# Token norm of a transformer trunk: squares on ScalarE and TensorE instead of GpSimd, one token buffer, a larger weight ring

### What does this kernel compute?

```python
def rms_norm(x, g):                      # x: 256 tokens x 4096
    return x * rsqrt(mean(x * x, axis=-1) + EPS) * g

def hybrid_layer(x, ...):
    h = rms_norm(x, norm_g)
    proj = h @ w_in                      # 4096 x (4*2048 + 6*512 + 48 + 2*4096), float32
    pool_u, pool_z, q, nsa_z, kc, vc, ks, vs, kw, vw, nsa_g, merge_g = split(proj)
    pool_out = pool_mixer(pool_u, pool_w, pool_scale) * silu(pool_z)
    ...                                  # q, k per-head norms; compressed, selected, window attention
    nsa_out = o * silu(nsa_z)
    gm = sigmoid(merge_g + merge_bias)
    y = gm[0] * (pool_out @ w_pool_up) + gm[1] * (nsa_out @ w_nsa_up)
    return x + y @ w_out
```

### Which lines change?

The eight pieces of x are squared by ScalarE, one after every third chunk from chunk 7 on, into two buffers that lie where the merge gates are kept later. TensorE multiplies a 128 x 128 matrix of ones with each (two fp32 matmuls of 512 columns for one piece), and all 16 add up in one PSUM bank, which then holds, in every partition, the sums for 2 x 256 tokens (even and odd rows of a piece). VectorE masks that bank with the identity and with the folding matrix and reduces it, so that each token's sum lands in its partition, both in the order of all 256 tokens and in the doubled order of the 64 own ones; GpSimd takes the power -0.5 of all three columns at once. The matmul that doubled the factors and its part of the table go. The token-major buffer is one instead of two, so that a block leaves PSUM only once the block before is turned. The ring of raw weights has 12288 columns (48 KB) instead of 10240.

```diff
@@ -172,7 +171,7 @@
     return places, np.maximum.accumulate(free).tolist()
 
 
-RAW_COLS, HI_COLS = 10240, 6144
+RAW_COLS, HI_COLS = 12288, 6144
 RAW_AT, RAW_FREE = ring([k.width for k in CHUNKS], RAW_COLS)
 HI_AT, HI_FREE = ring([k.width if k.kind != "compress" else 0 for k in CHUNKS], HI_COLS)
 assert all(c - free < LANDED for c, free in enumerate(RAW_FREE))
@@ trunk, buffers @@
-    gate = sized("gate", [P, 2, KT, OWN])
-    tok_at = region(4 * 2 * WIDTH)
-    tok = view("tok", tok_at, [P, 2, WIDTH])
-    x_sq = view("x_sq", tok_at, [P, XK * T])
-    x_sum = view("x_sum", tok_at + 4096, [P, XK * T])
+    gate_at = region(4 * 2 * KT * OWN)
+    gate = view("gate", gate_at, [P, 2, KT, OWN])
+    x_sq = view("x_sq", gate_at, [P, 2, XK * T])
+    tok = sized("tok", [P, WIDTH])
-    ones = sized("ones", [P, 1])
+    ones = sized("ones", [P, P])
     neg_half = sized("neg_half", [P, 1])
-    row_ms = sized("row_ms", [P, TT])
-    rstd = sized("rstd", [P, TT])
-    rstd2 = sized("rstd2", [P, 1])
+    row_ms = sized("row_ms", [P, TT + 1])
+    row_rs = sized("row_rs", [P, TT + 1])
+    rstd, rstd2 = row_rs[:, 0:TT], row_rs[:, TT:TT + 1]
@@ gpsimd @@
-            for i in range(X_PIECES):
-                pool.wait_ge(x_landed[i], 16)
-                piece = x[:, i * XK:(i + 1) * XK, :].rearrange("p k t -> p (k t)")
-                if i == 0:
-                    g.tensor_tensor(x_sum[:], piece, piece, ALU.mult).then_inc(sum_done, 1)
-                else:
-                    pool.wait_ge(sum_done, i)
-                    g.tensor_tensor(x_sq[:], piece, piece, ALU.mult).then_inc(sq_done, 1)
-                    pool.wait_ge(sq_done, i)
-                    g.tensor_tensor(x_sum[:], x_sum[:], x_sq[:], ALU.add).then_inc(sum_done, 1)
             pool.wait_ge(const_set, 2)
             pool.wait_ge(ms_done, 1)
-            power(rstd[:], row_ms[:]).then_inc(rstd_done, 1)
+            power(row_rs[:], row_ms[:]).then_inc(rstd_done, 1)
@@ scalar @@
+            def square_x(i):
+                if i >= 2:
+                    se.wait_ge(ss_psum, i - 1)
+                a.activation(x_sq[:, i % 2, :], x[:, i * XK:(i + 1) * XK, :].rearrange("p k t -> p (k t)"),
+                             ACT.Square).then_inc(sq_done, 1)
+
             def leave(b):
                 se.wait_ge(weights_free, END[b] + 1)
-                if b >= 2:
-                    se.wait_ge(block_turned, b - 1)
+                if b:
+                    se.wait_ge(block_turned, b)
                 src = ps[:, PAIR_OF[b] * NH, :]
                 if b in B_US:
                     a.activation(u[:, B_US.index(b), 0:BANK], src[0:NEAR], ACT.Copy, scale=rstd[0:NEAR, 0:1]).then_inc(
                         left_first, 1)
                 elif unscaled(b):
-                    a.activation(tok[:, b % 2, 0:BANK], src, ACT.Copy).then_inc(left_first, 1)
+                    a.activation(tok[:, 0:BANK], src, ACT.Copy).then_inc(left_first, 1)
                     if b in ACT_LEAVES:
-                        a.activation(tok[:, b % 2, BANK:WIDTH], ps[:, PAIR_OF[b] * NH + 1, :], ACT.Copy).then_inc(
+                        a.activation(tok[:, BANK:WIDTH], ps[:, PAIR_OF[b] * NH + 1, :], ACT.Copy).then_inc(
                             left_second, 1)
                 else:
                     if b == 0:
-                        se.wait_ge(rstd2_done, 1)
-                    a.activation(tok[:, b % 2, 0:BANK], src, ACT.Copy, scale=rstd2[:]).then_inc(left_first, 1)
+                        se.wait_ge(rstd_done, 1)
+                    a.activation(tok[:, 0:BANK], src, ACT.Copy, scale=rstd2).then_inc(left_first, 1)
                     split_hi(c)
+                for i in range(X_PIECES):
+                    if c == SQ_AT + SQ_EVERY * i:
+                        square_x(i)
@@ vector, leave @@
-                if b >= 2:
-                    dve.wait_ge(block_turned, b - 1)
+                if b:
+                    dve.wait_ge(block_turned, b)
 ...
-                    v.tensor_copy(tok[:, b % 2, BANK:WIDTH], src).then_inc(left_second, 1)
+                    v.tensor_copy(tok[:, BANK:WIDTH], src).then_inc(left_second, 1)
                 else:
-                    v.tensor_scalar(tok[:, b % 2, BANK:WIDTH], src, rstd2[:], None, ALU.mult).then_inc(left_second, 1)
+                    if b == 0:
+                        dve.wait_ge(rstd_done, 1)
+                    v.tensor_scalar(tok[:, BANK:WIDTH], src, rstd2, None, ALU.mult).then_inc(left_second, 1)
@@ vector @@
+            def mean_squares():
+
+                dve.wait_ge(ss_psum, X_PIECES)
+                dve.wait_ge(tab_landed, 16)
+                token = tmp[:].rearrange("p (t h n) -> p t h n", t=TT, h=2)
+                for h in range(2):
+                    sums = ps[:, SIDE, h * T:(h + 1) * T]
+                    m = v.tensor_tensor(token[:, :, h, :], sums.rearrange("p (t n) -> p t n", t=TT),
+                                        ident.unsqueeze(1).to_broadcast([P, TT, P]), ALU.mult)
+                m.then_inc(ss_step, 1)
+                dve.wait_ge(ss_step, 1)
+                v.reduce_sum(row_ms[:, 0:TT], tmp[:].rearrange("p (t n) -> p t n", t=TT), AX.X).then_inc(ss_step, 1)
+                dve.wait_ge(ss_step, 2)
+                own = tmp[:, 0:2 * OWN].rearrange("p (h n) -> p h n", h=2)
+                for h in range(2):
+                    m = v.tensor_tensor(own[:, h, :], ps[:, SIDE, h * T + HALO:h * T + NEAR], fold[:, 0:OWN], ALU.mult)
+                m.then_inc(ss_step, 1)
+                dve.wait_ge(ss_step, 3)
+                v.reduce_sum(row_ms[:, TT:TT + 1], tmp[:, 0:2 * OWN], AX.X).then_inc(ss_step, 1)
+                dve.wait_ge(ss_step, 4)
+                mean_plus_eps(row_ms[:], row_ms[:], D).then_inc(ms_done, 1)
-                if c == SS_AT + 2:
-                    dve.wait_ge(ss_psum, 1)
-                    mean_plus_eps(row_ms[:], ps[:, SIDE, 0:2], D).then_inc(ms_done, 1)
-                if c == SS_AT + 5:
-                    dve.wait_ge(dup_psum, 1)
-                    v.tensor_copy(rstd2[:], ps[:, SIDE, 2:3]).then_inc(rstd2_done, 1)
+                if c == MS_AT:
+                    mean_squares()
@@ tensor @@
+            def sum_squares(i):
+
+                pe.wait_ge(sq_done, i + 1)
+                for n in range(XK // 2):
+                    m = mm(ps[:, SIDE, :], ones[:], x_sq[:, i % 2, n * BANK:(n + 1) * BANK], start=(i == 0 and n == 0),
+                           stop=(i == X_PIECES - 1 and n == XK // 2 - 1))
+                m.then_inc(ss_psum, 1)
 ...
                     else:
-                        m = mm(turned[:, i, :], tok[:, b % 2, i * P:(i + 1) * P], fold[:, 0:OWN], start=True, stop=True)
+                        m = mm(turned[:, i, :], tok[:, i * P:(i + 1) * P], fold[:, 0:OWN], start=True, stop=True)
@@ tensor, loop @@
-                if c == SS_AT:
-
-                    pe.wait_ge(sum_done, X_PIECES)
-                    for t in range(TT):
-                        for k in range(XK):
-                            m = mm(ps[:, SIDE, t:t + 1], x_sum[:, k * T + t * P:k * T + (t + 1) * P], ones[:],
-                                   start=(k == 0), stop=(k == XK - 1))
-                    m.then_inc(ss_psum, 1)
-                if c == SS_AT + 3:
-                    pe.wait_ge(rstd_done, 1)
-                    pe.wait_ge(tab_landed, 16)
-                    mm(ps[:, SIDE, 2:3], tab[:, C_DUP:C_DUP + P], rstd[:, 0:1], start=True, stop=True).then_inc(
-                        dup_psum, 1)
+                for i in range(X_PIECES):
+                    if c == SQ_AT + SQ_EVERY * i + 1:
+                        sum_squares(i)
```

More of the change, by code:

```diff
@@ L80 @@
 C_DISTC = C_DIST + T
-C_DUP = C_DISTC + NC
-C_SLOPE = C_DUP + P
+C_SLOPE = C_DISTC + NC
 C_PAIR = C_SLOPE + PAIRS
@@ L186 @@
 XK = KT // X_PIECES
-SS_AT = 25
+SQ_AT, SQ_EVERY = 7, 3
+MS_AT = SQ_AT + SQ_EVERY * (X_PIECES - 1) + 3
 K_SQ, K_SUM, K_NORM, K_TURN = 6, 8, 12, 14
@@ L313, in trunk @@
     const_set = sem("const_set")
-    sq_done, sum_done = sem("sq_done"), sem("sum_done")
-    ss_psum, ms_done, rstd_done, dup_psum, rstd2_done = (
-        sem(n) for n in ("ss_psum", "ms_done", "rstd_done", "dup_psum", "rstd2_done"))
+    sq_done, ss_psum, ss_step, ms_done, rstd_done = (
+        sem(n) for n in ("sq_done", "ss_psum", "ss_step", "ms_done", "rstd_done"))
     left_first, left_second = sem("left_first"), sem("left_second")
@@ L608, in _ @@
                     se.wait_ge(weights_free, GATE_AT + 1)
-                    se.wait_ge(rstd2_done, 1)
-                    a.activation(g_tok[:], ps[:, TURNED, 0:GATES], ACT.Copy, scale=rstd2[:]).then_inc(gate_tok, 1)
+                    se.wait_ge(rstd_done, 1)
+                    a.activation(g_tok[:], ps[:, TURNED, 0:GATES], ACT.Copy, scale=rstd2).then_inc(gate_tok, 1)
                 if c == GATE_AT + 16:
@@ L1058, in turn_last @@
                     for i in range(4):
```

(7 more changed lines are left out.)

### What did one profiled run look like?

How to read it: one execution, slowest core, us unless ns; L and a number is a source line. 1 busy time by engine, 2 the same in 40 slices (tenths; PEclk the granted TensorE clock), 3 DMA queues, 4 the chain that set the end, 5 groups by cost and what they waited for, 6 DMA issues and landing times.

```text
span 1377.2 us, 13554 instructions; the slowest of 8 cores (1354.2 to 1377.2 us)
## 1 busy us (share of the span) xinstructions
PE 1261.4 (92%) x4986; PEld 971.4 (71%) x4986; DVE 1061.5 (77%) x922; ACT 905.9 (66%) x905; POOL 48.9 (4%) x29
## 2 busy tenths in 40 slices
PE   3699999999999999999999999999897888888887
PEld 3587677878988888888878777766575655655554
DVE  6977787777477887877787877688788787788876
ACT  4556667666455766767676766677777667677665
POOL 6400000000000000000000000000000000000000
PEclk9799998888887888888888888888777788878787
DMA  8799999999999999999999999999999899999997
GB/s 272 228 296 319 334 326 330 329 332 330 328 288 320 322 333 316 330 313 329 326 329 308 310 316 324 334 295 322 337 302 328 286 332 334 324 324 336 330 325 249
DMA packets 105858, 435.41 MB, mean 316 GB/s; under 512 B 11760, under 2 KB 12224, under 8 KB 105792
## 3 DMA queue, kind: packets, MB, share of 16 engines
q1 hardware_dynamic: 105792, 434.55, 96.8%
HBM read 433.97 MB, written 0.52 MB: 315 GB/s over the span
## 4 chain that ended last, share of the span: by engine, by line
PE 53%; DMA 30%; DVE 10%; ACT 5%; issue 2%; SPq 0%; ACTq 0%; DVEq 0%
PE ps L1013 26%; DMA raw<-weights 25%; PE ps L1027 15%; DVE w_lo L662 7%; DMA raw<-w_out 5%; PE ps L1000 5%; ACT w_hi L461 5%; PE ps L1049 3%; DVE act L668 2%; PE ps L964 1%; PE ps L1185 1%; PE ps L1170 0%; PE ps L1046 0%; PE ps L1176 0%; DVE tok L682 0%
## 5 line engine op out<-in xcount | busy, mean ns | idle before, releaser
L662 DVE TENSOR_TENSOR w_lo<-raw,w_hi 128x1024 fp32r<-128x1024 f32 (+1 forms) x711 | 960.1, 1373 | 278.4 <-ACT w_hi L461 273.4
L461 ACT ACTIVATE w_hi<-raw 128x1024 fp32r<-128x1024 f32 (+1 forms) x711 | 825.4, 1175 | 402.6 <-DMA raw<-weights 271.8
L1013 PE MATMUL ps<-w_hi,act 128*128 128x512 f32 x896 | 326.8, 450 | 58.1 <-DVE w_lo L662 57.5
L1013 PE MATMUL ps<-w_lo,act 128*128 128x512 f32 x896 | 309.2, 430 | 0.0
L1013 PEld LDWEIGHTS ps<-w_hi,act 128*128 128x128 f32 x896 | 180.9, 216 | 125.2 <-DVE w_lo L662 82.3
L1027 PE MATMUL ps<-w_hi,act 128*128 128x512 f32 x768 | 266.4, 432 | 0.0
L1013 PEld LDWEIGHTS ps<-w_lo,act 128*128 128x128 f32 x896 | 193.0, 215 | 40.5
L1027 PEld LDWEIGHTS ps<-w_hi,act 128*128 128x128 f32 x768 | 164.9, 217 | 32.1
L1027 PE MATMUL ps<-w_lo,act 128*128 128x512 f32 x384 | 164.7, 429 | 0.0
L1027 PEld LDWEIGHTS ps<-w_lo,act 128*128 128x128 f32 x384 | 83.2, 217 | 16.7
L1000 PE MATMUL ps<-w_hi,act 128*80 128x512 f32 x256 | 80.9, 444 | 4.8 <-DVE w_lo L662 4.8
(11 more groups left out here) (161 smaller groups left out, 643.7 us busy)
## 6 DMA issues: line engine op xcount, KB each, us to landing
raw<-weights SPq DMA_DIRECT2D x448, 512.0 KB, 10.1
raw<-weights SPq DMA_DIRECT2D x176, 768.0 KB, 8.8
raw<-w_out SPq DMA_DIRECT2D x64, 512.0 KB, 11.9
raw<-weights SPq DMA_DIRECT2D x16, 792.0 KB, 9.3
raw<-weights SPq DMA_DIRECT2D x16, 536.0 KB, 7.6
x<-x_t SPq DMA_DIRECT2D x8, 512.0 KB, 9.9
res<-x_res SPq DMA_DIRECT2D x1, 512.0 KB, 12.9
tab<-table SPq DMA_DIRECT2D x1, 336.5 KB, 7.9
```

What stands on the lines that cost most here:

```text
L461: a.activation(w_hi[:, hi_place(c)], raw[:, raw_place(c)], ACT.Copy).then_inc(hi_done, 1)
L662: v.tensor_tensor(w_lo[:, raw_place(c)], raw[:, raw_place(c)], up(w_hi[:, hi_place(c)]), ALU.subtract).then_inc(split_done, 1)
L1013: m = mm(ps[:, bank + n, :], st, w[:, n * BANK:(n + 1) * BANK], start=(k.first and part == 0), stop=(k.last and part == 1))
```

### How fast was the old version?

| | before |
|---|---|
| profiled execution, time | 1379.04 us |
| span of the profiled core (3) | 1377.2 us |
| spans of cores 0 to 3, granted clock | 1369.3 to 1377.2 us, 0.811 to 0.827 |
| spans of cores 4 to 7, granted clock | 1354.2 to 1362.4 us, 0.976 to 0.982 |
| PE busy | 1261.4 us (92%) |
| DVE busy | 1061.5 us (77%) |
| ACT busy | 905.9 us (66%) |
| POOL busy | 48.9 us (4%) |
| DMA | 435.41 MB, mean 316 GB/s |
| PE busy from 200 to 400, 400 to 800 us | 98%, 99% |
| PE busy from 1000 to 1200 us | 85% |

### What was predicted before the run?

VectorE was taken to bound the start and the weight stream the rest. Minus 14 us (clash), plus 4 (matmuls), minus perhaps 3 (ring) made minus 13, a little more against the two-run median: 1363 us, range 1350 to 1376.

### What happened to the run time?

Faster: a run takes 1.3% less time than it did.

The changed kernel took 1350.06 us (median of 11 runs, 1347.06 to 1354.12), the kernel before 1367.92 us (median of 10). The ratio is 0.9874, 95% interval 0.9855 to 0.9893: 17 us faster, 1.3%. The two runs of before that stood at the prediction had a median of 1377.6, 10 us above that of all ten.

What follows compares the result with a forecast made beforehand.

Steps and rivals of the forecast that it cites:

- The start is bound by VectorE, which GpSimd slows; that is 14 us.: From 20 to 60 us: with GpSimd's squares gone VectorE runs at short durations, and the stream wins back 14 us.
- Sixteen matmuls cost 4 us net.: Chunks 8 to 29: sixteen fp32 matmuls of 1.22 us, 20 us in all; ring and later slack leave 4 us.
- The clash is the whole gain, and the deeper ring gives back perhaps 3 us.: Ending GpSimd's slowing of VectorE at the start gains 14 us; the larger ring gives perhaps 3 us in later dips.
- The single token buffer costs nothing.: One token buffer has no visible cost, as blocks end 16 or more chunks apart nearly everywhere.
- The way to the slower side: the added matmuls lower the clock and TensorE is the bound to the end.: The matmuls' 20 us are paid whole and little of the start's gain survives: 1384 us; no chance of its own given.

### Why the prediction came out as it did

The main cause of the measured 17 us (ratio 0.9874) is that the weight stream stalls less, for two reasons. First, GpSimd no longer works beside VectorE in the first 60 us. Put back into the changed kernel with nobody reading its results, GpSimd's work brought the ratio to before back to 0.998. Second, the ring is larger: on one chip, the norm's part of the change alone took 1340.1 us, the whole change 1331.0, and before 1350.9, so 10.8 us are the norm's and the ring gives 9.1 us more. How the gain is split depends on the order. With GpSimd's squares as before, the larger ring and the single token buffer alone brought a ratio of 0.9887 (0.9831 to 0.9942), and the whole change had 0.9874, 0.9844 and 0.9846 in the three places where it was measured, so on top of the ring the norm's part adds 2 to 6 us, which this interval hardly tells from nothing.

The forecast (1363 us, from a median of 1377.6, 15 us down) had the direction. Of the 13 us by which it lay too high, 10 come from its start, as two runs gave 1377.6 us and ten gave 1367.92, and 3 from the size of the gain, 15 us where the medians lie 18 us apart. That the range's lower end of 1350 just held 1350.06 is luck. Point by point:

- *The start is bound by VectorE, which GpSimd slows; that is 14 us.* Right in mechanism, and at the low end in size. Four residual steps went from 7.52 to 1.67 us, and on one chip the stream of the first 60 us rose from 247 GB/s (before with one token buffer) to 309 (changed). At 330 GB/s that is 11 us in these 60 us alone. The changed kernel with GpSimd's work put back lay 23.4 us above the changed kernel with only 2 of the 16 new matmuls; less 5.4 us for the 14 matmuls, the clash is worth 18 us; by the ratios, 0.998 against the changed kernel's 0.9874, 14 us. Both are what the end of the clash is worth with the new norm's work in the kernel, not on the kernel before. The Trainium skill, "SBUF — State Buffer", section "Who interferes with whom", says that a VectorE instruction with two inputs in SBUF contends with a GpSimd instruction that reads SBUF, and that this contention is an exclusive lock. The traces agree with that rule: one residual step lasted between 472 and 2629 ns before, and the difference, 2.2 us, is within the lengths of single GpSimd operations (1.9 to 3.8 us). They show durations only, not what the engine waited for inside one.
- *Sixteen matmuls cost 4 us net.* Right in mechanism and near in size: with 14 of them left out the kernel was 5.4 us faster. One took 0.98 us, not the 1.22 that was read from a core at a clock of 0.83. They fall at 39 to 96 us, earlier than the stretch from 100 to 150 us by which I priced them; TensorE has no idle time there from 60 us on. The 5.4 us hold without the clash: while GpSimd still worked, all the added work, squares included, cost 11.1 us on top of the larger ring and the single token buffer, though with an interval of 7 us either way.
- *The clash is the whole gain, and the deeper ring gives back perhaps 3 us.* This step failed: the term was mis-sized by three times or more. Beside the new norm the ring gives 9.1 us, and on the kernel before, with the single token buffer, 13.6 us (ratio 0.9887), the larger part of what the whole change gains. The loss that it wins back sits in short stretches: from 60 to 100 us, where TensorE works off what the start left, and in two dips from 950 to 1050 us, behind a wait of 4 us for split weights and one of 9.7 us for the pooled activations. With the new norm and 40 KB the stream has 282 GB/s from 60 to 100 us and 307 from 950 to 1050, with 48 KB 322 and 320. The page of before had a sign of it: in its row of rates the slices at 1000 and 1070 us stand at 302 and 286 GB/s beside others of 322 to 337, while the row of DMA tenths reads 9 and 8 there.
- *The single token buffer costs nothing.* Right: with it alone the ratio was 1.0001 (0.9988 to 1.0014).
- *The way to the slower side: the added matmuls lower the clock and TensorE is the bound to the end.* It did not come. In the profiled execution all cores of the changed kernel ran at a granted clock of 0.983 to 0.991, in its other runs at 0.964 or above, and TensorE was busy 92% from 200 to 800 us.

What is left open: whether the ring's gain really shrinks beside the new norm (13.6 against 9.1 us, on two chips); what the end of the clash alone is worth on the kernel before, as no run took GpSimd's work away without adding the new norm's; and whether the added work really costs more beside the clash (11.1 us) than without it (5.4 us for 14 of the 16 matmuls).

### What carries over to other kernels?

Before moving work to an idle engine, compare the duration of the same instruction with and without that engine at work: GpSimd, busy for 4% of the span, cost 14 to 18 us here, because 36 us of its work, from 0 to 60 us, lay in the one stretch that VectorE bound. In a kernel bound by a stream, price the prefetch ring by the pauses of the consumer, not by the mean DMA share: look for short stretches of lower rate, ask what the consumer waited for, and add up the missing bytes. Work that is moved off one bound lands on the next one in line, so look at what is catching up in the stretch where it will land.

### What did the runs show that was not expected?

- With GpSimd's squares as before, a ring larger by a fifth moved no more bytes in the first 60 us (244.9 against 246.6 GB/s), but moved them earlier: on core 6, 337 GB/s from 20 to 40 us and then 157 from 40 to 60, instead of 235 and 224. Its gain appeared only behind that, at 318 and 334 GB/s from 60 to 80 and 80 to 100 us instead of 265 and 317.
- Of a two-record fp32 matmul of 128 x 128 by 512 columns, the busy time was 0.98 to 1.02 us at a granted clock near 1 and 1.22 us on a core with a mean of 0.83.
- Fourteen of the 16 new matmuls, 13.7 us of TensorE at 0.98 us each, cost the kernel 5.4 us even though TensorE was busy only 87% of the span.
